# Eight FFN weight tiles cast in the third block as well, and stored there

## The diff under test

Of the gate and up tiles, those whose number leaves 2 when divided by 3 are tiles 14, 17, 20, 23, 26, 29, 32 and 35: eight of 22. They are now cast from f32 in the first, the second and the third block, and are stored in the third. All other tiles are cast and stored as before, and the arithmetic is the same.

```diff
 LATE_STORE = frozenset(t for t in range(N_WT) if W_Q <= t < W_O or (t >= W_FG and t % 3))
+THIRD_STORE = frozenset(t for t in range(W_FG, W_FD) if t % 3 == 2)
...
-            order, stored, loaded, freed, once = ([], [], []), set(), [0, 0, 0], (set(), set(), set()), set()
+            order, stored, loaded, freed, casts = ([], [], []), set(), [0, 0, 0], (set(), set(), set()), {}
...
                     P.add("pool", lambda e: e.dma_start(out=dst, in_=wpack[tile]), R=after, W=[B_], dkey=f"wp{sl}")
-                    if tile in LATE_STORE and tile not in once:
-                        once.add(tile)
+                    if casts.get(tile, 0) < (tile in LATE_STORE) + (tile in THIRD_STORE):
+                        casts[tile] = casts.get(tile, 0) + 1
                         return
                     stored.add(tile)
```

## The computation

```python
def swiglu(x, w_gate, w_up, w_down):
    return (jax.nn.silu(x @ w_gate) * (x @ w_up)) @ w_down
...
h = h + jnp.concatenate([y_conv, y_gla], axis=-1) @ w_out[l]
h = h + swiglu(rms_norm(h, norm_ffn_g[l]), w_ffn_gate[l], w_ffn_up[l], w_ffn_down[l])
```

## Baseline

| what | before |
|---|---|
| time, median of 3 runs | 1532.19 us (1531.98 to 1574.51) |
| profiled execution's own time | 1533.17 us |
| its span, slowest core (core 4) | 1531.6 us |
| spans of the 8 cores | 1511.4 to 1531.6 us |
| TensorE busy in matmuls | 1433.6 us, 94% |
| VectorE, ScalarE, GpSimd busy | 792.0, 549.6, 266.5 us |
| HBM read, written | 276.22 MB, 46.40 MB |
| casting tile loads / loads of copies / stores of copies | 75 / 303 / 48 |

### One profiled run, no edit

How to read it: one execution, slowest core, us unless ns; L and a number is a source line. 1 busy time by engine, 2 the same in 40 slices (tenths; PEclk the granted TensorE clock), 3 DMA queues, 4 the chain that set the end, 5 groups by cost and what they waited for, 6 DMA issues and landing times.

```text
span 1531.6 us, 26341 instructions; the slowest of 8 cores (1511.4 to 1531.6 us)
## 1 busy us (share of the span) xinstructions
PE 1433.6 (94%) x8203; PEld 688.0 (45%) x8290; DVE 792.0 (52%) x1751; ACT 549.6 (36%) x976; POOL 266.5 (17%) x359
## 2 busy tenths in 40 slices
PE   4977899988999999999999999999999999999995
PEld 2444444434444444444444444444444444444442
DVE  3586275434654347545384356643484455744424
ACT  3654352434324344214523154223442145211102
POOL 2241240114201141002400133001410014000000
PEclk9989999999999999999999999999999999999998
DMA  9868997999878974497745985489744985375541
GB/s 193 215 169 197 184 212 172 203 236 258 215 208 236 247 227 150 146 219 241 213 145 173 210 273 166 147 200 232 244 154 143 219 239 174 114 211 178 187 163 55
DMA packets 128568, 297.55 MB, mean 194 GB/s; under 512 B 49056, under 2 KB 59680, under 8 KB 128432
## 3 DMA queue, kind: packets, MB, share of 16 engines
q1 hardware_dynamic: 66000, 199.92, 41.5%
q0 software_dynamic: 23904, 86.49, 25.8%
q10 hardware_dynamic: 38528, 9.44, 4.9%
HBM read 276.22 MB, written 46.40 MB: 211 GB/s over the span
## 4 chain that ended last, share of the span: by engine, by line
PE 79%; DMA 10%; issue 4%; ACT 4%; DVE 2%; POOL 0%; SPq 0%; DVEq 0%; ACTq 0%; POOLq 0%
PE ps L677 57%; PE ps L1297 17%; DMA wring<-wsc 4%; DMA wring<-wpack 4%; ACT yT L635 1%; PE ps L656 1%; PE ps L764 1%; PE ps L875 1%; DMA h<-xin 1%; DMA out<-h 1%; ACT rep L1030 0%; PE ps L1171 0%; PE ps L1198 0%; PE ps L1166 0%; PE ps L1069 0%
## 5 line engine op out<-in xcount | busy, mean ns | idle before, releaser
L677 PE MATMUL ps<-x2T,wring 128*128 128x512 bf16 (+1 forms) x2912 | 640.8, 374 | 21.7 <-DMA wring<-wsc 8.6
L677 PEld LDWEIGHTS ps<-x2T,wring 128*128 128x128 bf16 x2912 | 277.9, 98 | 345.7 <-issue 34.1
L1297 PE MATMUL ps<-wring,actT 128*128 128x512 bf16 x1368 | 305.6, 379 | 3.2 <-DMA wring<-wpack 1.0
L1281 DVE SCALAR_TENSOR_TENSOR ftmp<-ftmp,ps 128x512 f32<-128x512 f32 x176 | 120.7, 686 | 253.6 <-ACT ftmp L1280 253.3
L1280 ACT ACTIVATE ftmp<-ps 128x512 f32<-128x512 f32 x176 | 105.3, 599 | 353.4 <-PE ps L677 337.3
L1297 PEld LDWEIGHTS ps<-wring,actT 128*128 128x128 bf16 x1408 | 136.7, 98 | 168.7 <-issue 8.8
L677 PE MATMUL ps<-xT,wring 128*128 128x512 bf16 x736 | 165.9, 381 | 2.8 <-ACT xT L661 2.0
L1283 DVE SCALAR_TENSOR_TENSOR actT<-ftmp,ps 128x512 bf16<-128x512 f32 x176 | 120.1, 685 | 48.2 <-PE ps L677 43.8
L677 PE MATMUL ps<-wring,yT 128*128 128x512 bf16 x489 | 118.2, 383 | 7.9 <-issue 3.2
L677 PE MATMUL ps<-wring,xT 128*128 128x512 bf16 x488 | 115.5, 386 | 8.3 <-DMA wring<-wpack 4.8
L677 PEld LDWEIGHTS ps<-xT,wring 128*128 128x128 bf16 x736 | 71.7, 98 | 88.4 <-issue 5.8
(11 more groups left out here) (190 smaller groups left out, 1229.1 us busy)
## 6 DMA issues: line engine op xcount, KB each, us to landing
wring<-wsc SPq DMA_DIRECT2D x303, 512.0 KB, 5.0
wring<-wpack POOLq DMA_DIRECT2D x75, 512.0 KB, 9.5
wsc<-wring SPq DMA_DIRECT2D x48, 512.0 KB, 6.1
h<-xin POOLq DMA_DIRECT2D x28, 512.0 KB, 12.7
out<-h POOLq DMA_DIRECT2D x28, 512.0 KB, 5.4
rep<-vsc POOLq DMA_DIRECT2D x24, 543.0 KB, 8.6
rep<-vsc SPq DMA_DIRECT2D x8, 543.0 KB, 7.7
yT<-rep SPq DMA_DIRECT2D x64, 64.0 KB, 3.5
```

The source lines that it names most:

```text
L677: ins = e.matmul(pt_ap, lhsT=lhs(kc), rhs=rhs(kc), start=(kc == 0), stop=(kc == KC - 1))
L1281: P.add("dve", lambda e: e.scalar_tensor_tensor(out=th[:], in0=th[:], scalar=1.0, in1=pg[:], op0=ALU.add, op1=ALU.mult), R=[Bpg, Bth], W=[ ...
L1297: ins = e.matmul(ps[t][:], lhsT=actT[:, j, t * 128:(t + 1) * 128], rhs=wd3[:, j - j0, :], start=(j == 0), stop=(j == NJ - 1))
```

## Timing with the edit

Change in run time: +0.39%.

The changed kernel takes 1540.01 us (median of 20 runs), the kernel before 1536.69 us in the same number. The ratio is 1.0039 with a 95% interval of 1.0024 to 1.0055; unlike the two medians, it leaves out the runs in which one half of the chip worked at a lower clock. On the 1532.19 us of the first runs that is 6 us slower. In the profiled executions, one of each kernel, the mean span of the eight cores rises from 1522.6 to 1531.1 us, by 8.5 us. The mean span of the kernel before differs by about 3 us from one of its executions to the next (standard deviation 3.3 us over 27 later ones), so the 8.5 us describe this pair of traces, and the 6 us the kernels.

The account below looks back on a forecast made before the run. The prediction took TensorE to bound the kernel, busy 1433.6 of 1531.6 us. It summed 1532 minus 3 (second block) plus 2 (third block) to about 1531 us, within 1522 to 1540 in 8 cases of 10.

Parts of the forecast that it names:

- Most of the extra 4.5 us per tile lies inside the lead of the prefetch: Third block: eight cast loads land at 9.5 us against 5.0 for copies, mostly hidden; first two or three show, 1 to 3 us lost.
- The DMA share of 0.77 and 0.44 leaves room: Third block: the DMA engines were taken to have room for the eight casts, each followed by a store of 6.1 us.
- GpSimd issues the casts in order with its own work, which may cost part of that: Third block: GpSimd's in-order issue of the casts may cost part of the prefetch lead; no separate size given.
- 2 to 4 of the 7.2 us come back in the second block: Second block: removing eight stores wins back 2 to 4 of 7.2 us that TensorE waits for two weight tiles being cast.
- two or three of the eight stores: Second block: the two slow casts share the DMA engines with perhaps two or three stores, of about 17 us transfer for all eight.
- The rival that was named: Third block: all eight casts show their extra 4.5 us, 36 us against 3 won, giving 1565 us; slower by over 2%, chance 0.02.

## Afterwards

### Why the prediction was wrong

**The main cause.** A gain of about 1 us was forecast, and the kernel became 6 us slower (ratio 1.0039, interval 1.0024 to 1.0055). The change makes the third of the eight blocks 8.8 us longer (187.2 us against 178.4, mean of eight cores, one profiled execution of each kernel), and 7.3 us of that hang on one tile: with tile 17 left out of the change the block took 179.9 us. Tile 17 is the gate tile of the fourth pair of gate and up tiles that TensorE works through in the block. It is loaded while four output stores and four loads of the next rows, 512 KB each, are in flight. Before the change it came as a bf16 copy that landed 13.0 us after its issue, just in time. As a cast it is issued by GpSimd behind these row loads, 2.9 us later against the release of its SBUF slot, and lands 15.7 us after its issue. TensorE stands for 5.7 us in place of 0.8. With the four row loads held until later, all eight casts in place, the cast landed in 11.0 us and the block took 179.1 us.

**What the clock adds.** TensorE's idle time in the third block grows by 6.5 us (3.0 to 9.5), 4.9 of them at tile 17's pair. The other 2.3 us of the loss are the clock: behind the waits it is at its lower level, and TensorE does 4.6 us more of its work there (2.0 to 6.6 us), which at half speed is 2.3 us. The prediction had no such term, although the profile before showed a granted clock of 0.96 in the stretch of its longest waits, from 340 to 380 us. The Trainium skill, "TensorE: Matmul & The Clock Gate", section "HAM oscillation — how this bites in real kernels", tells of waits for DMAs after which work goes on at the lower clock, and prices the time at the lower level at 1 - 1.2/2.4 of it. This trace agrees for the time at the lower level in which TensorE worked (4.6 us more of it, 2.3 us lost); the 1.9 us of it that lay inside the waits cost nothing on top.

**"Most of the extra 4.5 us per tile lies inside the lead of the prefetch; the first two or three tiles may show: 1 to 3 us lost."** This is the step that failed. It was right that most of the eight casts are hidden: the seven others together cost 1.5 us (179.9 against 178.4). It had the place about right as well, since tile 17 is the third of the eight to be loaded in the block. What it had wrong is the lead: at this tile nothing was left of it. The 4.5 us is the difference of two medians over the whole run (9.5 and 5.0 us to landing), and at tile 17 neither holds: a copy needs 13.0 us there and a cast 15.7. From the release of the slot to the moment at which TensorE wants tile 17 there are 13.1 us, so there was no slack before the change. The tile's lateness (2.9 us of issue and 2.7 of landing) went almost whole to TensorE, 4.9 us of wait. Instead of 1 to 3 us the block lost 8.8.

**"The DMA share of 0.77 and 0.44 leaves room."** This was the premise of that step. For tile 17 there was no room, as the 0.77 is a mean over 40 us. In slices of 10 us, the kernel before has this between 540 and 580 us (busy us of PE, PEld, DVE, ACT and POOL, clock, DMA share, GB/s):

```profile
540.00:550.00 10.00, 10.00 (x48) 4.56 (x47) 7.15 (x10) 2.57 (x5) 3.27 (x6) 1.00 0.82 261
550.00:560.00 10.00, 10.00 (x159) 6.12 (x158) 1.42 (x3) 6.85 (x18) 3.12 (x5) 1.00 0.95 264
560.00:570.00 10.00, 8.50 (x44) 4.12 (x43) 4.24 (x7) 3.86 (x7) 5.37 (x6) 1.00 0.84 276
570.00:580.00 10.00, 10.00 (x48) 4.55 (x47) 5.25 (x9) 7.38 (x13) 7.27 (x6) 1.00 0.45 157
```

The DMA engines are at 0.95 in the slice in which most of tile 17's load lies (549.75 to 563.36 us on this core), and at 0.45 once it no longer matters. In the changed kernel, on core 6, they are full from the first output store to the landing of tile 17, and TensorE is busy for about half of the slice from 570 to 580 us, at a clock of 0.68:

```profile
548.00:575.00 27.00, 21.93 (x217) 11.77 (x216) 9.20 (x13) 10.01 (x23) 9.96 (x14) 0.97 1.01 285
570.00:580.00 10.00, 5.20 (x13) 2.26 (x14) 0.69 (x1) 1.23 (x3) 0.77 (x2) 0.68 0.95 259
```

**"GpSimd issues the casts in order with its own work, which may cost part of that."** GpSimd's order did delay the issue: tile 17 went out 2.9 us later in the changed kernel, and 1.2 us later when only its copy was moved to GpSimd. By itself the place on GpSimd did no harm: with the copy issued by GpSimd the block took 178.1 us.

**"2 to 4 of the 7.2 us come back in the second block."** This step failed too. It held that taking eight stores out of the second block would speed up the casts that TensorE waits for there. Nothing came back: the waits are 7.4 us on the same core, and the block takes 193.6 us against 192.4, within the spread of the cores, although the DMA share between 340 and 380 us fell from 0.96 to 0.83. The prediction reckoned with two or three of the eight stores beside the casts that TensorE waits for. That much the trace before bears out, but they were not what made the casts slow. On core 4 the waits end at 342 and 381 us, for tiles 25 and 28. By then three of the eight stores had begun: tile 14's at 336.7 us, tile 26's at 346.5, which had landed 14 us before tile 28 was issued, and tile 17's at 375.2, for the last 5.6 us of tile 28's 17. The other five come after the last wait. The slow casts stand beside the output stores and row loads of the second block, which stay; that these make the casts slow there too is likely from the third block, but was not tried.

**The rival that was named**, all eight casts with 4.5 us each and 1565 us, was far off. What made the kernel slower was mainly one cast in the one full stretch.

**What stays open.** Cast and neighbours do not add up cleanly. Tile 17's cast alone cost 5.1 us, and leaving it out of eight brought 7.3. Part of the difference is in its issue: 1.5 us late alone, and 2.9 us late with the seven others, which push the output stores back (the last lands 3.3 us before the third pair's start with tile 17 alone, and 1.7 us in the changed kernel). With tile 16 cast in place of tile 17 the block still lost 4.6 us, as its cast and store ran among the output stores, these and the row loads behind them came later, and plain copies then landed after 15.1 and 16.8 us. The Trainium skill, "DMA: Bandwidth & Descriptors", section "Queues, rings and completion order", says that each DMA engine takes turns between its queues, packet by packet. The trace agrees so far as tile 17's copy on SyncE's queue was not spared by the row loads on GpSimd's (13.0 us to landing beside them, 7.4 without). How much of the cast's time is the f32 read, the conversion or the sharing of the engines was not measured apart.

### What to carry to other kernels

Price a transfer by its landing time at the place where it will run, in slices as short as the lead of its prefetch; a median over the run or a share over 40 us hides the one stretch that has no slack. Before moving bytes to another block, list what else is on the DMA engines around each moved tile, and keep heavier loads away from bursts of stores and loads, or move the burst: holding four row loads back by 20 to 25 us took 8.1 us off this block. Waits of TensorE can cost more than themselves, since the clock can drop behind them; here 6.5 us more of idle time came with 2.3 us of slower work.

### What the runs showed of the hardware

- A 512 KB load of a bf16 copy landed after 3.6 us in a quiet moment of the third block (tile 16) and after 13.0 us, two loads on (tile 17), beside four output stores and four row loads; without the row loads it was 7.4 us.
- The same tile cast from f32 landed after 15.7 us beside them and after 11.0 us without the row loads. The cast of tile 20, later in the same block, took 5.9 us.
- The last block to the end is 130.6 us on every core of the changed kernel and 132.0 us on every core before. It goes with seven or eight tiles stored in the third block, and with tile 17 alone it is 132.1 us. The cause was not traced; it makes the loss smaller, not larger.
